# A stick-breaking attention and pooling layer on eight cores: order of the attention matmuls, of the first projections and of the weight loads, and the engine of a cast

## The diff under test

Three things. (1) In attention, the logits of pair i+2 and the values of pair i alternate bank by bank: first bank's logits, first bank's values, second bank's logits, second bank's values. (2) At the start, eleven x buffers stand in place of eight; x tiles from the fifth on are issued only when the first weights have landed; the projections of a chunk of four tiles follow directly behind its tiles, spread over the next tiles; the transposed tiles leave PSUM on ScalarE in place of VectorE in the first sequence; the pooling weights (slot 2, w_pool, the scales) are loaded in head 0's attention in place of the start; the pooling halves of the first sequence go one head later; the state_pool rows are loaded and transposed in the first sequence's start in place of the second's. Later loads of slot 2 in the heads stand behind the pooling sums in GpSimd's order. (3) VectorE makes only the f32 copy of keys and values, and GpSimd casts keys and values to bf16 from that copy; key transposes, values and the reuse of the two f32 buffers wait for these casts.

```diff
--- before.py
+++ after.py
...
-NXS = 8
...
 GS = 8
-HALVES = {0: [0], 1: [1], 2: [2], 3: [3], 4: [4], 5: [5], 6: [], 7: [6, 7]}
+HALVES = [{0: [], 1: [0], 2: [1], 3: [2], 4: [3], 5: [4], 6: [5], 7: [6, 7]},
+          {0: [0], 1: [1], 2: [2], 3: [3], 4: [4], 5: [5], 6: [], 7: [6, 7]}]
...
-            add("kv_ev", s=s, h=h, tt=2 * t2, n=n, use=hold["use"])
-            ready[("v", s, h, t2)] = hold["use"]
-        return [("pe", 0.87, half(0)), ("pe", 0.87, half(1)), ("ev", 1.55, evac)]
+            add("kv_ev", s=s, h=h, tt=2 * t2, n=n, use=hold["use"], x=dict(kvb=kvb_at.get(n - 2, 0)))
+            ready[("v", s, h, t2)] = kvb_at[n] = tick("kvb") + 1
+        return [("pe", 0.87, half(0)), ("pe", 0.87, half(1)), ("ev", 0.7, evac)]
...
-                pieces = group("u", s, 0, u, tc, t0, wd, ("u", s, g, tc, j), last=end and j == 1, j=j, p=p)
-
-                def pool(p=p, j=j):
+                pieces = group("u", s, 0, u, tc, t0, wd, ("u", s, g, tc, j), j=j, p=p)
+
+                def pool(p=p, j=j, end=end):
...
                     add("pool", s=s, g=g, j=j, x=x)
+                    if end and j == 1:
+                        load_next(u.slot)
...
+            if not paired:
+                add("A1", x=p)
...
-            add("C", x=p)
+            add("C", x=p, x2=nxt)
...
+        def first_pool_weights():
+            load_next(2)
+            plan[-1].x = dict(hn=count["norm"], use=PU[(s, 0)].last)
+            add("scales")
...
                 pe_q[:] = [pc for it in ex for pc in it]
                 total = sum(pc[1] for pc in pe_q if pc[0] in ("pe", "pe!"))
...
             if i + 2 < S:
-                a1(i + 2)
-            av(i)
+                a1(i + 2, True)
+            av(i, pairs[i + 2] if i + 2 < S else None)
...
-            for k in range(1, NXS - 1):
-                plan_xin(s, order[k], 0)
+            for k in range(1, NXS):
+                plan_xin(s, order[k], 0, 0 if k < 4 else 64)
+                if k == 3:
+                    add("sload")
             add("seq", s=s, x=dict(out=None))
+            first = 1 if s == LAST else 0
             gi = 0
+
+            def chunks_of(n):
+
+                return len(prj) if n >= NQ else 4 * n + n // 2
+
             plan_stats(s, order[0])
             for k in range(len(order)):
-                if k + NXS - 1 < len(order):
-                    plan_xin(s, order[k + NXS - 1], 0)
-                if k + 1 < len(order):
+                if k + 1 < len(order) and k != first + 3:
                     plan_stats(s, order[k + 1])
+                if k + NXS < len(order):
+                    plan_xin(s, order[k + NXS], 0)
                 plan_turn()
-                if k in (11, 14):
-                    load_next(2 if k == 11 else 1)
-                    plan[-1].x = dict(hn=k)
-                while gi < len(prj) and gi < (k - 3) * len(prj) / 16:
-                    run_pieces(prj[gi])
-                    gi += 1
-            add("scales")
+                if k == 12:
+                    load_next(1)
+                    plan[-1].x = dict(hn=k, use=None)
+                m = chunks_of((k + 1 - first) // 4)
+                for _ in range(4 if k == first + 3 else 1 if k % 4 != 2 else 2):
+                    if gi < m:
+                        run_pieces(prj[gi])
+                        gi += 1
+                if k == first + 3 and k + 1 < len(order):
+                    plan_stats(s, order[k + 1])
             while gi < len(prj):
                 run_pieces(prj[gi])
                 gi += 1
+            for half in range(2):
+                add("spool", half=half, use=pj_bank())
         else:
             add("seq", s=s, x=dict(out=last_out["u"]))
             for it in prj:
                 run_pieces(it)
-        if s == LAST:
-            for half in range(2):
-                add("spool", half=half, use=pj_bank(), x=dict(hn=count["norm"]))
         plan_attention(s)
...
+            def logits(x, hi):
+
+                z, K, s, h = x["z"], x["K"], x["s"], x["h"]
+                zt = psZ[z.b // 2]
+                u = ready[("q", s, h, x["c"])]
+                w.wait_ge(free[u.b], u.k + 1)
+                for un in x["units"]:
+                    if (un["off"] >= 512) != hi:
+                        continue
+                    off, a0, qn = un["off"], un["a0"], un["qn"]
+                    if off < 512:
+                        w.wait_ge(free[z.b], z.k)
+                    else:
+                        w.wait_ge(free[z.b2], z.k2)
+                    if x["kind"] == "p":
...
+                if hi == (x["n1"] > 512):
+                    ins.then_inc(full[z.b], 1)
+
+            def values(x, hi):
+
+                z, o, K, s, h = x["z"], x["o"], x["K"], x["s"], x["h"]
+                if x["first"]:
+                    w.wait_ge(free[o.b], o.k)
+                fst = x["first"] and not hi
+                for un in x["units"]:
+                    if (un["off"] >= 512) != hi:
+                        continue
+                    off, a0, qn = un["off"], un["a0"], un["qn"]
...
+                        w.wait_ge(free[z.b], z.k + 1)
+                    else:
+                        w.wait_ge(free[z.b2], z.k2 + 1)
+                    for g, kb in enumerate(un["groups"]):
+                        if x["kind"] == "p":
+                            w.wait_ge(s_kvb, ready[("v", s, h, kb // 2)])
+                            v_ap = vtok[h % 2][:, kb, :]
...
                 elif p.kind == "kt":
-                    w.wait_ge(free[x["src"].b], x["src"].k + 1)
+                    w.wait_ge(s_kvb, x["src"])
...
+                    for hi in range(2 if x["n1"] > 512 else 1):
+                        logits(x, hi == 1)
...
+                    nxt = p.x2
+                    for hi in (False, True):
+                        if nxt is not None and (nxt["n1"] > 512 or not hi):
+                            logits(nxt, hi)
+                        if x["n1"] > 512 or not hi:
+                            values(x, hi)
...
+                elif p.kind == "norm_ev" and p.s == 0:
+                    u = p.use
+                    w.wait_ge(full[u.b], u.f)
+                    e.activation(out=hT[:, :, p.tt * 128:p.tt * 128 + p.rows], in_=pst3(u.b)[:, :, 0:p.rows],
+                                 func=AF.Copy).then_inc(free[u.b], 1)
...
-                elif p.kind == "norm_ev":
+                elif p.kind == "norm_ev" and p.s > 0:
...
+                    w.wait_ge(s_kvb, x["kvb"])
                     w.wait_ge(full[u.b], u.f)
-                    e.tensor_copy(out=kvst[sl][:, :, :, :].rearrange("p j t c -> p t j c"), in_=pv)
-                    e.tensor_copy(out=vtok[p.h % 2][:, p.tt:p.tt + 2, :], in_=pv[:, :, 1, :])
-                    e.tensor_copy(out=ktokb[:, p.tt % 8:p.tt % 8 + 2, :], in_=pv[:, :, 0, :]).then_inc(free[u.b], 1)
+                    e.tensor_copy(out=kvst[sl][:, :, :, :].rearrange("p j t c -> p t j c"), in_=pv).then_inc(free[u.b], 1)
...
+                        if x["use"] is not None:
+                            w.wait_ge(full[x["use"].b], x["use"].f)
...
+                elif p.kind == "kv_ev":
+                    sl = p.n % 2
+                    w.wait_ge(free[p.use.b], p.use.k + 1)
+                    e.tensor_copy(out=ktokb[:, p.tt % 8:p.tt % 8 + 2, :], in_=kvst[sl][:, 0, :, :])
+                    e.tensor_copy(out=vtok[p.h % 2][:, p.tt:p.tt + 2, :], in_=kvst[sl][:, 1, :, :]).then_inc(s_kvb, 1)
...
-                elif p.kind == "spool" and p.half == 0:
-                    w.wait_ge(s_hn, x["hn"])
+                elif p.kind == "sload":
                     e.dma_start(out=spt[0:POOLBUF, :], in_=spool).then_inc(s_spt, 16)
...
+                    w.wait_ge(s_w[0], x["w0"])
```

More of the change, by code:

```diff
@@ L20 @@
 MASKV = -240.0
-NXS = 8
+NXS = 11
 NXL = 3
@@ L79 @@
     x: dict = None
+    x2: dict = None
 def build_nc(NSEQ=2, T=2048, PAST=4096, DS=64):
@@ L177, in build_nc @@
     cst = [alloc("cst%d" % i, [128, GS, 128], BF16) for i in range(NCU)]
-    spt = nc.alloc_sbuf_tensor_at("spt", [16, D], F32, offset=(part_d + 31) // 32 * 32)
     offs["at"] = region
@@ L200, in build_nc @@
     assert offs["at"] <= region
+    spt = nc.alloc_sbuf_tensor_at("spt", [16, D], F32, offset=gb_at + 8192)
     psZ = [nc.alloc_psum_tensor("psZ%d" % i, [128, 1024], F32) for i in range(2)]
@@ L298, in build_nc, with plan_xin @@
     x_read = [(0, 0)] * (NXS + NXL)
-    def plan_xin(s, tt, mt):
+    def plan_xin(s, tt, mt, w0=0):
         b = tick("xfirst") % NXS if s == 0 else NXS + tick("xlate") % NXL
@@ L304, in plan_xin @@
         xin_q.append(add("xin", s=s, tt=tt, n=b, rows=128 if tt < TT else DS,
-                         x=dict(fill=x_fill[b], mt=mt, sq=x_read[b][0], hn=x_read[b][1], pod=count.get("pout", 0))))
+                         x=dict(fill=x_fill[b], mt=mt, sq=x_read[b][0], hn=x_read[b][1], w0=w0, pod=count.get("pout", 0))))
     def plan_stats(s, tt):
@@ L337, in build_nc @@
     ready = {}
+    kvb_at = {}
```

(65 more changed lines are left out.)

## The computation

```python
def rmsnorm(x, g):
    xf = x.astype(jnp.float32)
    y = xf * lax.rsqrt(jnp.mean(xf * xf, axis=-1, keepdims=True) + EPS)
    return (y * g.astype(jnp.float32)).astype(x.dtype)
...
def stick_breaking(q, k, v, q_start):
    z = jnp.einsum('bqhd,bkhd->bhqk', q, k, preferred_element_type=jnp.float32) * (SB_HEAD_DIM ** -0.5)
    mask = kpos[None, :] < qpos[:, None]
    log_beta = jax.nn.log_sigmoid(z)
    log_1m = jnp.where(mask, log_beta - z, 0.0)
    after = lax.cumsum(log_1m, axis=3, reverse=True) - log_1m
    a = jnp.where(mask, jnp.exp(log_beta + after), 0.0)
    out = jnp.einsum('bhqk,bkhd->bqhd', a, v.astype(jnp.float32))
...
# h = rmsnorm(x); [q | k | v | g_a | u | g_b | m] = h @ w_in
# pb = (trailing mean of u over 2, 4, 8, 16 frames, minus u) @ w_pool per group, times pool_scale
def merge_out(x, att, ga, pb, gb, mg, w_br_a, w_br_b, w_out):
    y_a = (att * jax.nn.silu(ga)) @ w_br_a
    y_b = (pb * jax.nn.silu(gb)) @ w_br_b
    gate = jax.nn.sigmoid(mg)
    m = gate[..., :D_MODEL] * y_a + gate[..., D_MODEL:] * y_b
    return x + m @ w_out
```

## The kernel as it stood

| what | value |
| --- | --- |
| time, median of 3 runs | 2142.09 us (2138.77 to 2142.77) |
| profiled execution, its own time | 2139.57 us |
| its span (slowest of 8 cores) | 2137.9 us (cores 2127.3 to 2137.9) |
| busy: TensorE / ScalarE / VectorE / GpSimd | 1913.0 (89%) / 1177.5 (55%) / 978.7 (46%) / 607.1 us (28%) |
| TensorE busy in 0-40, 40-80, 80-120 us | 6.7, 30.7, 27.4 us |
| mean DMA rate in 0-20, 20-40, 40-60, 60-80, 80-100 us | 225, 168, 132, 97, 125 GB/s |
| TensorE busy in 200-600 us (first sequence, heads) | 375.1 us |
| TensorE busy in 1000-1100 us (second sequence begins) | 79.5 us |
| TensorE busy in 1100-1700 us (second sequence, heads) | 560.5 us |

### Its profile

The page is one execution under the profiler, slowest core; times in us unless marked ns, Lnnn a source line. Parts: engine busy times, 40 slices in busy tenths (PEclk is TensorE's granted clock), DMA queues, the critical chain, the costliest instruction groups (busy, mean ns, idle before and its releaser), DMA issues.

```text
span 2137.9 us, 37284 instructions; the slowest of 8 cores (2127.3 to 2137.9 us)
## 1 busy us (share of the span) xinstructions
PE 1913.0 (89%) x11572; PEld 1020.5 (48%) x11784; DVE 978.7 (46%) x1909; ACT 1177.5 (55%) x1809; POOL 607.1 (28%) x894
## 2 busy tenths in 40 slices
PE   3799999999997799998869999999999978899998
PEld 1455455555553344454535555555555533444443
DVE  3465554554552312355636545464655524212126
ACT  3167777777786633212247677676777857211124
POOL 1343333222202222321043534334233132233210
PEclk9899999999999999999989999999999999999999
DMA  7903413512514256659653655437366362244227
GB/s 171 124 26 46 62 33 46 68 32 41 72 39 60 22 123 114 89 117 202 210 60 49 78 64 65 56 52 85 54 73 80 59 76 28 23 40 40 21 72 264
DMA packets 327605, 162.06 MB, mean 76 GB/s; under 512 B 240572, under 2 KB 312252, under 8 KB 327416
## 3 DMA queue, kind: packets, MB, share of 16 engines
q0 software_dynamic: 238208, 63.45, 31.2%
q1 hardware_dynamic: 89208, 96.22, 15.1%
HBM read 171.77 MB, written 51.30 MB: 104 GB/s over the span
## 4 chain that ended last, share of the span: by engine, by line
PE 73%; issue 7%; DMA 6%; ACT 6%; DVE 5%; POOL 3%; SPq 1%; DVEq 0%; ACTq 0%; POOLq 0%; another core or an unknown queue 0%
PE psP L921 13%; PE psZ L1078 10%; PE psP L932 8%; PE psP L1078 8%; PE psP L961 5%; PE psZ L1031 5%; PE psZ L1002 5%; PE psO L1061 5%; PE psZ L1015 4%; PE psO L1078 3%; ACT SP L1151 2%; DMA y_p<-o 2%; DVE acc L1295 2%; DMA W<-w_in 2%; PE psZ L1090 1%
## 5 line engine op out<-in xcount | busy, mean ns | idle before, releaser
L1295 DVE TENSOR_TENSOR acc<-acc,SP 128x512 bf16<-128x512 bf16 (+3 forms) x584 | 259.6, 445 | 372.8 <-ACT SP L1151 338.8
L921 PE MATMUL psP<-hT,W 128*128 128x512 bf16 (+1 forms) x1749 | 387.6, 355 | 29.5 <-DMA W<-w_in 10.6
L1144 ACT ACTIVATE E<-psZ 128x1024 f32<-128x1024 f32 (+3 forms) x344 | 305.2, 887 | 140.3 <-PE psZ L1002 70.5
L1151 ACT ACTIVATE SP<-E 128x1024 bf16<-128x1024 f32 (+3 forms) x344 | 316.2, 919 | 0.2
L1157 ACT ACTIVATE AT<-psZ 128x512 bf16<-128x512 f32 (+2 forms) x344 | 188.3, 547 | 163.3 <-PE psZ L1031 146.0
L932 PE MATMUL psP<-W,hT 128*128 128x256 bf16 x2048 | 257.9, 273 | 5.3 <-DVE qT L1223 2.7
L1031 PE MATMUL psZ<-acc,negones 128*128 128x512 bf16 (+3 forms) x576 | 199.8, 347 | 56.4 <-DVE acc L1295 52.2
L921 PEld LDWEIGHTS psP<-hT,W 128*128 128x128 bf16 x1792 | 158.4, 98 | 188.7 <-issue 36.1
L1346 POOL DMA_DIRECT2D W<-w_in x128 | 113.9, 901 | 448.7 <-PE psP L921 261.3
L1015 PE MATMUL psZ<-SP,negtri 128*128 128x512 bf16 (+2 forms) x584 | 212.9, 370 | 16.1 <-ACT SP L1151 13.8
L932 PEld LDWEIGHTS psP<-W,hT 128*128 128x128 bf16 x2048 | 198.0, 98 | 60.3 <-issue 10.2
(11 more groups left out here) (157 smaller groups left out, 2665.4 us busy)
## 6 DMA issues: line engine op xcount, KB each, us to landing
W<-w_in POOLq DMA_DIRECT2D x128, 256.0 KB, 7.7
k_p<-kvst SPq DMA_DIRECT2D x128, 128.0 KB, 1.9
v_p<-kvst SPq DMA_DIRECT2D x128, 128.0 KB, 2.0
xt<-xp SPq DMA_DIRECT2D x32, 512.0 KB, 4.3
o<-xp SPq DMA_DIRECT2D x32, 512.0 KB, 6.1
y_p<-o SPq DMA_DIRECT2D x32, 512.0 KB, 5.9
xs<-xp SPq DMA_DIRECT2D x16, 512.0 KB, 13.6
cst<-ck POOLq DMA_DIRECT2D x32, 256.0 KB, 6.6
```

The lines of the kernel that those rows point to most:

```text
L921: ins = e.matmul(ps[u.b][:, 0:p.wd], lhsT=W[p.u.slot][:, kc, col, :], rhs=hT[:, kc, p.t0:p.t0 + p.wd], start=kc == 0, stop=kc == KC - 1)
L1144: e.activation(out=E[i % 2][0:K, a:b], in_=psZ[z.b // 2][0:K, a:b], func=AF.Exp).then_inc(s_e, 1)
L1151: e.activation(out=SPb[i % 2][0:K, a:b], in_=E[i % 2][0:K, a:b], func=AF.Ln, bias=1.0).then_inc(s_sp, 1)
L1295: e.tensor_tensor(out=un["out"][0:K, a0:a0 + n], in0=un["in"][0:K, a0:a0 + n], in1=sp[0:K, off:off + n], op=ALU.add).then_inc(s_acc, 1)
```

## Expected

TensorE was taken as busy 89% of the span, with most to win where it starves at the two sequence starts. Gains of 16, 10 and 5 us sum to 31: 2142 - 31 = 2111 us, range 2088 to 2133.

## On the chip

The kernel needs nearly the same time, 0.46% less.

| | before | after |
| --- | --- | --- |
| median time | 2141.68 us (6 runs) | 2131.37 us (6 runs, 2128.31 to 2136.49) |
| ratio, 95% interval | | 0.9954 (0.9939 to 0.9969) |
| span of the profiled execution | 2137.9 us | 2129.4 us |

What follows compares the result with a forecast made beforehand.

Steps and rivals of the forecast that it cites:

- The first start: First sequence's start: earlier weights 8 us, store stall 6 us and moved gates 2 us net, in sum about 16 us won.
- earlier weights: First start: x held back to four tiles until the weights land, slot 2 taken out; first weights 8 us earlier.
- half of a store's stall: First start: the 11.72 us store, crowded by loads of slots 1 and 2, put at half, 6 us less.
- pooling gates that move into later heads: Ahead of the first attention: 9.24 us of gates go, about 7 us of matmuls come back at full clock, 2 net.
- The second start: Second sequence's start: the 11.0 us wait for the pooling state disappears; a few transposes move to the first start, so 10 us.
- The heads: Attention heads: alternation and VectorE's relief, against GpSimd's casts and waits in its order, net about 5 us won.
- the alternation: Heads: values of one bank run while ScalarE finishes the other, covering part of TensorE's 14.4 us wait for AT.
- VectorE's relief: Heads: VectorE loses two casts of about 0.4 us per eviction, which may trim TensorE's 52.2 us wait for acc.
- the price of GpSimd's casts: Heads: GpSimd gets 256 casts of 0.4 to 0.5 us; key transposes and buffer reuse wait in its order.
- The way to slower: Casts behind GpSimd's pooling sums stall VectorE half a microsecond on each of 128 evictions: 64 us, 2175 us; slower 0.09.

## Looking back

### Why the prediction was right in direction and wrong in size

**The main cause.** The work on the two sequence starts alone, with the casts on VectorE, the logits ahead of the values and the weight loads in their old order, made the kernel 28.5 us faster (2114.8 us, ratio 0.9867, of 2142 us). The rest of the change gave 18.6 us of that back (0.9954 less 0.9867, of 2142 us), and did so in the attention heads: at the first exp the whole change led by 19.5 us and the starts alone by 19.7, at the first merge by 4.1 and 16.7. The largest share is a side edit: GpSimd issues the next slot-2 weights (those of the pooling branch) behind its pooling sums in place of ahead of them. With that alone put back the whole change took 2120.8 us in place of 2131.4, 10.6 us less by the medians and 12.6 by the ratios.

**The first start, forecast 16 us: right in its sum, not in its terms.** With the starts' part alone the first merge begins 16.7 us earlier (median over the cores of the profiled execution). The forecast had counted 8 us for earlier weights, 6 for half of a store's stall and 2 for pooling gates that move into later heads. The weights land 12.4 us earlier (25.64 against 38.02 us), and the store of 11.72 us leaves the chain whole. Yet the first exp starts only 19.7 us earlier, 9.24 of which are the moved gates. By an estimate from these numbers that leaves some 10 us for weights and store, where 14 were counted; and as the lead falls by only 3.0 us until the first merge, the gates gave some 6 us, where 2 were counted. That the two errors cancel is luck. Where the rest of the weights' and the store's gain went is seen in part: from 40 to 60 us TensorE is busy for 12.9 us at a granted clock of 0.72 in the changed kernel, where it was busy for 16.1 us at 0.91.

**The second start, forecast 10 us: right.** The wait for the pooling state is gone (11.0 us on the core of the profile, 7.5 on the median core), and the lead grows by 11.4 us there with the starts alone (16.9 to 28.3).

**The heads, forecast 5 us won: this step failed.** The parts that act there lost 18.6 us in place of winning 5. The forecast weighed two gains, from the alternation and from VectorE's relief, against the price of GpSimd's casts, and left a fourth term out.

- The slot-2 load's new place in GpSimd's order was not priced at all, though the forecast named GpSimd's order as the danger for the casts. Four DMA issues hold GpSimd for 3.55 us; put in front of the memsets of acc, they made a TensorE wait of 4.29 us out of one of 2.9, with a granted clock of 0.50 in the 5 us behind it in place of 0.66, and put in front of casts they raised the key transposes' waits from 6.0 to 11.8 us. Over the heads the clock lacked 18.8 us to full speed on the median core, 8.5 with the load put back. The Trainium skill, Perfetto Trace Analysis, section on the per-instruction lifecycle, says that GpSimd runs its instructions in strict order; the trace agrees, with the first memset at 292.76 us, as the four issues of 3.55 us from 289.26 us end.
- VectorE's relief was taken for a shorter wait for acc, the running sums of SP (the softplus) that VectorE adds up for TensorE. VectorE's busy time fell by 84.6 us, some 76 of them the casts, and the wait stayed: 52.2 us before, 52.0 after, and 49.3 with the starts and VectorE's casts against 50.0 with the starts and GpSimd's. The additions themselves wait: of the 421.8 us that VectorE stands idle ahead of them, 382.6 us are for ScalarE's SP. Ahead of the additions that open a chain, behind which TensorE's wait for acc mostly stands (40.3 of 52.0 us), it idles 14.3 us for SP and 8.9 for GpSimd's memsets of acc, which no cast taken off VectorE shortens. In exchange key transposes waited for GpSimd, 4.7 us even with the loads in their old place.
- The alternation was taken for cover of TensorE's wait for AT, the attention weights that ScalarE's second exp writes (14.4 us before). That wait is 12.1 us with the starts alone and 12.3 with the alternation added; the wait for SP rose from 15.9 to 18.4 us. A likely reason, not tested by itself, is that the second bank's logits, which release the exp, now stand behind a value matmul.

**The way to slower** (VectorE stalled on the two f32 buffers, half a microsecond on each of 128 evictions) did not happen: ahead of the 128 f32 copies VectorE is idle for 24.9 us with GpSimd's casts, 24.2 of them for TensorE, against 26.8 before, and a cast takes 0.45 us, within the estimate of 0.4 to 0.5. The Trainium skill, GPSIMD Engine Reference, Engine selection, puts one-input work on GpSimd at roughly the line rate; the trace agrees, 452 ns from SBUF against 415 for VectorE's cast of the same size from PSUM.

**What stays open.** With the loads in their old place, casts and alternation together still cost 6 us against the starts alone (2120.8 against 2114.8); added singly to the starts they gave ratios of 0.9894 and 0.9901, not told apart from 0.9867 beyond their intervals, and they do not add up. One profiled execution of each leans to the casts (at the first merge the starts alone lead by 16.7 us, with the alternation by 14.1, with the casts by 9.2). Which of them to blame is not shown.

### What to carry to other kernels

Price every reordering in an in-order engine's queue, also that of a load, by what stands next behind it: here sets of four issues, 3.55 us each, cost 11 to 13 us over the kernel when they stood in front of small work that TensorE awaited, against the same issues at a place where GpSimd was idle. Before an engine is relieved, ask what the awaited instruction itself waits for: 85 us less work on an engine that was 46% busy bought nothing that shows here, and its additions mostly waited for another engine. And when a change has several parts, follow the lead from stage to stage: here that showed which stage gave it back, and the runs with parts put back then showed which part.

### What the runs showed of the hardware that was not expected

A stall of a few microseconds in the middle of dense work cost a good part of itself again through the clock: after the 4.29 us wait TensorE ran the next 5 us at a granted clock of 0.50, so up to 2.5 us more. Even after the wait of 2.9 us, with the load put back, 5 us show 0.66. VectorE's additions hardly felt 256 more GpSimd instructions (acc additions of 128x512: 473 ns before, 478 after). The same copy of a transposed tile took 1014 ns on ScalarE and 683 on VectorE.
